# Rotary key rows placed in the spare rows of two low-rank blocks

**Trace summary.** One profiled execution on the slowest core, in us unless ns is written; L12 is line 12 of the kernel. 1 busy time (PEld: TensorE's weight loads), 2 busy tenths in 40 slices (PEclk: granted clock), 3 DMA queues, 4 the chain that ended last, 5 costly groups with the idle time before them and its releaser, 6 DMA issues. The chain is left out here.

```text
span 1251.8 us, 24804 instructions; the slowest of 8 cores (1241.2 to 1251.8 us)
## 1 busy us (share of the span) xinstructions
PE 1136.0 (91%) x11234; PEld 647.6 (52%) x11234; DVE 532.7 (43%) x845; ACT 309.5 (25%) x595; POOL 129.6 (10%) x62
## 2 busy tenths in 40 slices
PE   4478888999999999999999679997899999999985
PEld 1234446887877777787778546533222222222221
DVE  6757653657576666666665236112011111111112
ACT  3311114233333333333332223201121111111112
POOL 0411102211111111111111320000000000000000
PEclk9777777999999999999999869898899999999999
DMA  9999965245454545454546459799699999999996
GB/s 284 309 303 343 340 221 184 94 170 177 170 178 170 183 169 193 167 195 166 174 172 189 152 194 321 276 331 336 216 303 344 345 331 342 345 332 341 341 335 236
DMA packets 47809, 312.14 MB, mean 249 GB/s; under 512 B 5332, under 2 KB 5332, under 8 KB 15448
## 3 DMA queue, kind: packets, MB, share of 16 engines
q1 hardware_dynamic: 46840, 307.94, 72.5%
q10 hardware_dynamic: 864, 2.62, 0.7%
HBM read 309.49 MB, written 1.05 MB: 248 GB/s over the span
## 5 line engine op out<-in xcount | busy, mean ns | idle before, releaser
L710 DVE CUSTOM_DVE_ANT_0 work<-work,vec 128x2048 f32<-128x2048 f32 x96 | 240.3, 2510 | 50.1 <-DMA work<-in_w_mod 49.7
L1878 DVE SCALAR_TENSOR_TENSOR ff_conved<-ff_ut,vec,ff_conved 128x64 f32<-128x64 f32 x88 | 24.5, 278 | 311.5 <-ACT ff_conved L1806 311.0
L521 POOL TENSOR_TENSOR w_lo<-w_raw,w_hi 128x1024 fp32r<-128x1024 f32 x42 | 103.9, 2476 | 490.0 <-ACT w_hi L541 490.0
L1004 PE MATMUL bank<-h_hi,w_hi 128*128 128x512 f32 x272 | 117.8, 433 | 1.7 <-DVE z L703 1.7
L1004 PE MATMUL bank<-h_hi,w_lo 128*128 128x512 f32 x272 | 117.0, 430 | 0.1
L1004 PE MATMUL bank<-h_lo,w_hi 128*128 128x512 f32 x272 | 111.0, 408 | 0.0
L958 PE MATMUL bank<-z 64*64 64x64 f32 x3072 | 99.2, 219 | 0.7
L958 PEld LDWEIGHTS bank<-z 64*64 64x64 f32 x3072 | 94.5, 136 | 5.9 <-issue 5.9
L976 PE MATMUL bank<-piece,work 128*128 128x320 f32 x128 | 54.8, 590 | 38.3 <-DVE work L716 38.3
L885 DVE TENSOR_TENSOR z<-bank,con 128x512 f32<-128x512 f32 x40 | 27.7, 692 | 137.0 <-PE bank L958 137.0
L1727 PE MATMUL bank<-stream_h,ff_h 128*64 128x512 f32 x328 | 80.7, 614 | 1.9 <-DMA stream_h<-in_w_up 1.9
(11 more groups left out here) (291 smaller groups left out, 1481.6 us busy)
## 6 DMA issues: line engine op xcount, KB each, us to landing
work<-in_w_mod SPq DMA_DIRECT2D x96, 1024.0 KB, 7.4
stream_h<-in_w_up SPq DMA_DIRECT2D x41, 1024.0 KB, 24.0
work<-in_w_up SPq DMA_DIRECT2D x33, 1024.0 KB, 21.2
work<-in_w_down SPq DMA_DIRECT2D x22, 1024.0 KB, 31.3
w_raw<-in_w_in SPq DMA_DIRECT2D x42, 512.0 KB, 6.1
stream_h<-in_w_down SPq DMA_DIRECT2D x15, 1024.0 KB, 26.1
piece<-in_pieces SPq DMA_DIRECT2D x16, 896.0 KB, 10.3
stream_ring<-in_w_up SPq DMA_DIRECT2D x14, 1024.0 KB, 22.8
```

Of the source, the lines that this page charges most:

```text
L521: pool.tensor_tensor(m["w_lo"][:, u % 2, :], m["w_raw"][:, u % 2, :], m["w_hi"][:, u % 2, :].bitcast(F32), ALU.subtract).then_inc(s["lo_re ...
L710: dve.tensor_tensor_reduce(buf[:, u % MSLOTS, :], buf[:, u % MSLOTS, :], silu[:], 1.0, vec(m, "b_mod", c), ALU.mult, ALU.add, accum_out=m[ ...
L1004: mm = pe.matmul((b_k if j < 2 else b_v)[:], w[:, u % 2, i * P:(i + 1) * P], h[:, k_, :], start=k_ == 0 and n % 3 == 0, stop=k_ == KD - 1 ...
L1878: dve.scalar_tensor_tensor(out=conved[:, v, j % 4, :], in0=ut[:, v, j % 4, HALO - 1:N - 1], scalar=conv(n, 4 * v + 1), in1=conved[:, v, j ...
```

**Timings so far.**

- time, median of 3 runs: 1248.69 us (1245.59 to 1251.81)
- the profiled execution: its time, its span: 1253.62 us, 1251.8 us
- granted TensorE clock, mean (slowest core; die 0, die 1): 0.936; 0.957, 0.946
- TensorE matmul busy: 1136.0 us (91%)
- VectorE busy: 532.7 us (43%)
- ScalarE busy: 309.5 us (25%)
- GpSimd busy: 129.6 us (10%)
- read from memory: 309.49 MB, 248 GB/s over the span

**Reference program.**

```python
p = h @ w_in[l]
r, k, v, wd, ad, gd = jnp.split(p_shifted, [W, 2*W, 3*W, 3*W + 96, 3*W + 192], axis=-1)
w_log = -jax.nn.softplus(-(w0 + jnp.tanh(wd) @ w_decay_up)) - 0.5
a = jax.nn.sigmoid(a0 + ad @ w_iclr_up)
...
q_lat, kv_lat, k_rope = jnp.split(p, [512, 768], axis=-1)
k_rope = apply_rope(k_rope.astype(f32), cos, sin)
...
s = (einsum('bqhd,bkhd->bhqk', qn, k_nope) + einsum('bqhr,bkr->bhqk', qr, k_rope)) * scale
```

**Patch.** The 64 rotary columns move into the two groups of 32 zero columns. They come out of the first pass in rows 96 to 127 of `lat2` and `lat3`, the tanh leaves them out, and in the last round two small matmuls with a 32x32 identity put them into `b_k`, from where VectorE copies them. Stage 9 has only the eight query units, 48 products, spread by a table of its own, with the rounding of units placed at other points of ScalarE's order.

```diff
@@ -309,11 +309,13 @@
 
 SHARE = {"start": 10, "first": 8, "second": 3, "solve": 4, "solved": 5, "chain": 3, "end": 1}
 STAGE_PRODUCTS = 4 * UNIT_PRODUCTS
+LAST_SHARE = {"start": 4, "first": 4, "second": 1, "solve": 2, "solved": 3, "chain": 2, "end": 0}
 assert sum((SHARE["start"], 5 * SHARE["first"], 5 * SHARE["second"], SHARE["solve"], SHARE["solved"],
             (NCH - 1) * SHARE["chain"], SHARE["end"])) == STAGE_PRODUCTS
 KV_STAGES = NPAIR
 LAST_STAGE = NPAIR + 1
-UNITS_IN = 4 * KV_STAGES + 2 + KD // 2
+Q_UNITS = KD // 2
+UNITS_IN = 4 * KV_STAGES + Q_UNITS
 PAIR_MODS = (MODS - 2 * KD) // NPAIR
 
 
@@ -328,7 +330,7 @@
              "sq", "small_in", "gate_kept", "r", "norm", "decay_in", "sw_in", "sw", "L", "scan_x", "iclr_in", "a_in",
              "spread", "ss", "norm_root", "kk", "t2", "k2", "rk", "rk_sum", "b", "e_in", "e_ex", "e_inv", "rt", "ac", "kc", "bc", "bonus",
              "prod", "mt", "xtm", "xm", "x0", "xt0", "ak", "rbk", "tp", "t", "xp", "xtp", "xe", "xte", "tr", "tre",
-             "tu", "tu_a", "tu_d", "gt", "g", "r2", "hp", "st", "yp", "y", "q_kept", "q_turned", "lat_kept")
+             "tu", "tu_a", "tu_d", "gt", "g", "r2", "hp", "st", "yp", "y", "q_kept", "q_turned", "lat_kept", "rope_k")
 
     with nc.cleanup_on_exit(), ExitStack() as ctx:
         s = {n: nc.alloc_semaphore("mx_" + n) for n in names}
@@ -494,7 +496,7 @@
                 after = (2, 4, 5)
                 if p == NPAIR - 1:
                     units = list(range(stage_unit(LAST_STAGE, 4), UNITS_IN))
-                    after = (1, 3, 3)
+                    after = (1, 3, 5)
                 for n, u in enumerate(mods):
                     load_mod(u)
                     if n == 0 and p + 2 < NPAIR:
@@ -615,7 +617,8 @@
                 act.activation(own[:, n * OCOLS:(n + 1) * OCOLS], bank[3 + n][:, 0:OCOLS], ACT.Copy).then_inc(s["own"], 1)
             round_unit(stage_unit(1, 1))
             act.wait_ge(s["lat"], 1)
-            act.activation(lat2[:], lat2[:], ACT.Tanh).then_inc(s["lat_ready"], 1)
+
+            act.activation(lat2[0:P - QT], lat2[0:P - QT], ACT.Tanh).then_inc(s["lat_ready"], 1)
             squared_keys(0)
             act.wait_ge(s["latg"], 2)
             act.activation(latg[:], latg[:], ACT.Sigmoid).then_inc(s["latg_ready"], 1)
@@ -653,22 +656,22 @@
                 if ahead:
                     norm_root(q)
                     iclr_tanh(q)
+                if not ahead:
+                    round_unit(stage_unit(LAST_STAGE, 2))
                 level(1)
                 turned(1, AW[:, :, 0:CH])
-                round_unit(stage_unit(p + 2, 2))
+                round_unit(stage_unit(p + 2, 2 if ahead else 3))
                 level(2)
                 turned(2, Kt[:])
                 if ahead:
                     exponents(q)
+                else:
+                    round_unit(stage_unit(LAST_STAGE, 4))
                 level(3)
                 turned(3, Bt[:])
-                round_unit(stage_unit(p + 2, 3))
-                if not ahead:
-                    round_unit(stage_unit(LAST_STAGE, 4))
+                round_unit(stage_unit(p + 2, 3 if ahead else 5))
                 turned(4, AW[:, :, CH:P])
                 level(4)
-                if not ahead:
-                    round_unit(stage_unit(LAST_STAGE, 5))
                 act.wait_ge(s["tu"], 2 * p + 1)
                 act.activation(TU[:, 0:4, :], four(b_t[:]), ACT.Copy).then_inc(s["tu_a"], 1)
                 if not ahead:
@@ -679,8 +682,8 @@
                     act.activation(S[:, c + 1, :], src, ACT.Copy, scale=dCs[:, p % 2, c:c + 1]).then_inc(s["st"], 1)
                     if ahead and c == 2:
                         round_unit(stage_unit(p + 3, 0))
-                    if not ahead and c in (0, 2, 4):
-                        round_unit(stage_unit(LAST_STAGE, 7 + c // 2))
+                    if not ahead and c == 1:
+                        round_unit(stage_unit(LAST_STAGE, 7))
                 act.wait_ge(s["yp"], p + 1)
                 act.activation(y_out[:, p, :], b_x[:, 0:NT_OWN], ACT.Copy).then_inc(s["y"], 1)
                 if ahead:
@@ -731,8 +734,7 @@
                 if f < KV_STAGES:
                     shifted(k, b_k[:], 8 + f, "kv")
                 else:
-                    rows = (slice(0, P), HALF[0])[f - KV_STAGES]
-                    dve.tensor_copy(z[rows, (12, 14)[f - KV_STAGES], :], b_k[rows]).then_inc(s["lat_kept"], 1)
+                    dve.tensor_copy(z[:, 12, :], b_k[:]).then_inc(s["lat_kept"], 1)
 
             def values(f):
                 if f:
@@ -937,7 +939,11 @@
                     r_tile(q)
                     own_bonus(q)
                 sum_mod(next(mods))
-                keys(p + 2)
+                if p + 2 < LAST_STAGE:
+                    keys(p + 2)
+                else:
+                    dve.wait_ge(s["rope_k"], 1)
+                    dve.tensor_copy(z[HALF[0], 14, :], b_k[HALF[0]]).then_inc(s["lat_kept"], 1)
                 sum_mod(next(mods))
                 sum_mod(next(mods))
                 if p + 2 < LAST_STAGE:
@@ -982,21 +988,18 @@
 
             def product(f, x):
 
-                if f < LAST_STAGE or x < 2 * UNIT_PRODUCTS:
-                    j, n, per = x // UNIT_PRODUCTS, x % UNIT_PRODUCTS, UNIT_PRODUCTS
-                else:
-                    j, n, per = 2 + (x - 2 * UNIT_PRODUCTS) // 6, x % 6, 6
+                per = UNIT_PRODUCTS if f < LAST_STAGE else 6
+                j, n = x // per, x % per
                 u = stage_unit(f, j)
                 if n == 0:
                     pe.wait_ge(s["lo_ready"], u + 1)
-                if x % (2 * UNIT_PRODUCTS) == 0:
-                    if f < LAST_STAGE:
-                        pe.wait_ge(s["kv"], 2 * (f - 1) + 1 + x // (2 * UNIT_PRODUCTS))
-                    else:
-                        pe.wait_ge(s["lat_kept"], 1 + x // (2 * UNIT_PRODUCTS))
+                if f < LAST_STAGE and x % (2 * UNIT_PRODUCTS) == 0:
+                    pe.wait_ge(s["kv"], 2 * (f - 1) + 1 + x // (2 * UNIT_PRODUCTS))
+                if f == LAST_STAGE and x == 0:
+                    pe.wait_ge(s["lat_kept"], 2)
                 w, h = split(n % 3)
                 if per == 6:
-                    k_, i = 2 * (j - 2) + n // 3, n // 3
+                    k_, i = 2 * j + n // 3, n // 3
                     mm = pe.matmul(b_v[:], h[:, k_, OWN], w[:, u % 2, i * T:(i + 1) * T], start=k_ == 0 and n % 3 == 0,
                                    stop=k_ == KD - 1 and n % 3 == 2)
                 else:
@@ -1086,9 +1089,10 @@
 
                 def fill(gap):
 
-                    for x in range(done[0], done[0] + SHARE[gap]):
+                    share = SHARE[gap] if ahead else LAST_SHARE[gap]
+                    for x in range(done[0], done[0] + share):
                         product(p + 2, x)
-                    done[0] += SHARE[gap]
+                    done[0] += share
 
                 def after(name, i=0, n=1):
                     pe.wait_ge(s[name], p * n + (i + 1))
@@ -1135,6 +1139,13 @@
                 mm.then_inc(s["prod"], 1)
                 if ahead:
                     decay(q)
+                else:
+
+                    pe.wait_ge(s["lat_kept"], 1)
+                    for n, tile in enumerate((lat2, lat3)):
+                        mm = pe.matmul(b_k[n * QT:(n + 1) * QT], con(m, "ident")[P - QT:P, P - QT:P],
+                                       tile[P - QT:P, :], start=True, stop=True)
+                    mm.then_inc(s["rope_k"], 1)
                 fill("start")
                 if ahead:
                     small(q)
@@ -1933,14 +1944,14 @@
     w = a["w_in"][0]
     lo = [3072, 3168, 3264, 3520, 4032, 4288, 4352]
     mu = a["mu_shift"][0]
-    pad = zeros(D, 32)
-
-    pieces = np.concatenate([w[:, :1024], w[:, lo[2]:lo[3]], w[:, lo[0]:lo[1]], pad, w[:, lo[1]:lo[2]], pad,
+    rope_lo, rope_hi = w[:, lo[5]:lo[5] + 32], w[:, lo[5] + 32:]
+
+    pieces = np.concatenate([w[:, :1024], w[:, lo[2]:lo[3]], w[:, lo[0]:lo[1]], rope_lo, w[:, lo[1]:lo[2]], rope_hi,
                              w[:, 1024:1024 + P], w[:, 2048:2048 + P]], 1).reshape(KD, P, PIECE)
     parts = []
     for p in range(1, NPAIR):
         parts += [w[:, g * 1024 + p * P:g * 1024 + (p + 1) * P] for g in range(1, 3)]
-    parts += [w[:, lo[4]:lo[5]], w[:, lo[5]:], w[:, lo[5]:]]
+    parts += [w[:, lo[4]:lo[5]]]
     w_q_in = np.ascontiguousarray(w[:, lo[3]:lo[4]].reshape(KD // 2, 2, P, T).transpose(0, 2, 1, 3)).reshape(-1, P, UNIT)
     w_in = np.concatenate([units(np.concatenate(parts, 1), 8), w_q_in])
     z32 = np.zeros(32, np.float32)
```

**Outcome.** The kernel now needs 1.4% less time.

The kernel after takes 1231.4 us (median of 3 runs, 1230.8 to 1232.1), and the ratio to the kernel before is 0.9862, interval 0.9821 to 0.9902: 1.4% faster, about 17 us of 1248.7 us (12 to 22 us by the interval). The forecast was 25.5 us. The profiled execution took 1232.1 us, with a span of 1230.3 us on its slowest core, core 7 again. In some executions of any of these kernels one die runs at a lower granted clock and the time is some per cent longer; all times and ratios here are those of the other executions.

A forecast was written before the change was run, and what follows sets the result against it. The last round was taken to be bound by waits for query units, not matmul capacity. Savings of 11.5 + 12 + 3.5 us less 1.5 us gave 25.5 us, all reaching the end: 1223 us, between 1214 and 1236 us.

The forecast's parts named there:

- the last round waits and isn't short of matmul capacity: Last of eight rounds: TensorE busy only 67.00 of 84.40 us, waiting on query units that come late with two buffers.
- The removed matmul time: Levels of the last round: 48 rotary products at 0.24 us each no longer run, saving 11.5 us.
- The idle time: Last round: spreading the query units shrinks TensorE's idle time from 17.4 to about 5 us, saving 12 us.
- The higher clock in the tail: Tail of the last round: running at the high clock gives another 3 to 4 us.
- The round as a whole: Last round: savings of 11.5, 12 and 3.5 us less 1.5 us of new work, 25.5 us in sum.
- I expect the whole amount to reach the end: Behind the last round: attention and feed-forward, loads included, start when it ends, so all 25.5 us reach the end.
- the way to the other side: Last round: half filling idles TensorE, clock falls to 1.2 GHz, query weights come late; near 1257 us; slower: chance 0.01.
- The rotary turn: Last round: two small matmuls of 512 columns turn the rotary rows, costing about 1.5 us.

**Why the prediction was right and where it was wrong.**

The main cause of the measured outcome: the last of the eight rounds got 23 us shorter (median of the cores 82.5 to 59.2 us), since two units of weights no longer pass through it and the other eight are spread over all of it; and about 8 us were lost again directly behind it on four of the eight cores, because the load of the query weights lost its lead. From the end of the round to the scores these four took 37 to 39 us, where all took 29 to 30 us before. The time of the kernel, which goes by the slowest core, fell by 17 us.

Point by point:

- That the last round waits and isn't short of matmul capacity was right. With 46 of the 48 rotary products left out of the kernel before, and all else kept, the round fell by only 6.4 us, and TensorE still waited 15.5 us for remainders on core 7. Dropping the two units without spreading the rest gave 14.1 us, the spreading 9.2 us more.
- The removed matmul time was put at 11.5 us. That is what TensorE's busy time loses by it, but not what it is worth by itself: the products stood in the levels, the five dependent steps of the round's first part. Up to the first query product TensorE had been idle for none of 30.1 us; without the rotary products it was idle for 2.8 of 22.6 us. The part behind the levels stayed almost as long (28.4 to 27.5 us).
- The idle time was the term most in error: from 17.4 to about 5 us, so 12 us. The row it was read from runs 1.9 us beyond the round's end; the round itself had 16.2 us idle on core 7. It shrank to 10.4 us, by 5.8 us. One wait of 7.28 us at the end of the levels was left, for a unit whose load stood in the queue behind modulation loads. With the last unit loads put ahead, that wait was 1.5 us on five of eight cores and the round 52.9 us.
- The higher clock in the tail was put at 3 to 4 us, with no row behind the figure. TensorE's busy time in the round fell by 18.1 us on core 7 (67.4 to 49.3). With 11.5 us of products gone and 1.05 us of new work, the rest, about 7.7 us by my estimate, is the clock, 0.86 in the round before and 0.94 after.
- The round as a whole was forecast 25.5 us shorter and got 23.3 us shorter. That it came so close is partly luck: 6 us too much for the idle time and 4 us too little for the clock nearly cancelled.
- The step that failed: "I expect the whole amount to reach the end". The loads do not all start when the round ends. Those of the query weights lie over the modulation buffers, start when the last modulation row is summed, and had been hidden under the round's slow tail. The lead shrank from 13.7 to 0.6 us on core 7. The core then waited 1.86 us for the data, and the clock granted to TensorE was 0.55 over the next 12.7 us, so that 64 matmuls took 12.7 us instead of 7.2. The clock was the larger part of the 8.5 us by which this stretch grew on that core. I had named the late query weights only as a part of the way to the other side, and not priced them in the likeliest case.
- That this is the cause was shown by moving the last three modulation sums ahead in VectorE's order and nothing else: the wait went away on all cores, the query matmuls took 7.2 us on all, the stretch 29.2 to 30.1 us, and the ratio to the kernel before was 0.9786, where the kernel after beside it had 0.9893.
- The rotary turn was rightly small: put at 1.5 us, with no row behind that either, its matmul instructions (four, not two) took 1.05 us.

The sum for core 7, slowest in both: its round began 6.4 us earlier, was 23.9 us shorter, the stretch to the scores 8.5 us longer and all behind it 0.3 us longer: 21.5 us, from 1251.8 to 1230.3. The 6.4 us are mostly variation of the first pass on that core and not the change: over the eight cores the median start of the round moved from 655.3 to 653.0 us.

**What to carry to other kernels.**

A stage that gets shorter takes away the time under which the loads of the next stage were hidden: before forecasting that a gain reaches the end, look for what the next stage reads first, when its load is issued, and what that issue waits for. In a queue that serves several streams in order, a load with a free buffer is late when one without a buffer stands ahead of it. Work used as filling is worth less than its own time where it covers gaps between dependent steps, which open when it is gone. And before moving work into an idle stretch of an engine, see whether that stretch is still idle once the other repair is made.

**What the runs showed of the hardware.**

A wait of 1.1 to 2.5 us for a load, right before a run of matmuls, cost much more than its length. In three traces (two of the kernel after, one of it with the unit loads earlier), all 11 cores that waited took 11.6 to 13.5 us for 64 query matmuls, and all 13 that didn't took 7.2 us. The short waits of the stretch ahead (3.06 us for ScalarE) were there on both kinds of core. Core 7's granted clock was 0.50 at 716 to 720 us, about 0.92 in the next 8 us, and 0.50 from 728 to 740 us; TensorE was busy for 2.1 of the 4 us from 724 to 728, in which it waited, and all the time from there on.

VectorE and GpSimd got in each other's way. On core 7 of the kernel after, the four modulation sums of the last round that started while GpSimd was computing a remainder took 3.8 to 4.4 us on VectorE, the other four 2.3 us each. One of each kind, with the remainder under the first:

```profile
679.73 2.35 POOL L523 TENSOR_TENSOR w_lo<-w_raw,w_hi 128x1024 fp32r<-128x1024 f32 x1 [3.58 <-ACT w_hi L543]
...
679.82 4.40 DVE L713 CUSTOM_DVE_ANT_0 work<-work,vec 128x2048 f32<-128x2048 f32 x1
685.63 2.34 DVE L713 CUSTOM_DVE_ANT_0 work<-work,vec 128x2048 f32<-128x2048 f32 x1
```

Neighbouring cores seem not to be independent in their loads. The load of the query weights took 10.5 us on core 0, which read 382 GB/s in the 11 us ahead of its query matmuls, and 14.0 us on core 7 (276 GB/s in 13 us, with 0.88 of its transfer engines busy). In both traces of the kernel after the core that issued it later in its own time was the late one of every pair, 8 of 8. The Trainium skill, "HBM Reference", Specifications (TRN2), says that the two cores of a domain share its bandwidth, and that a core streaming alone gets more than its share. That agrees with these numbers as far as they go; no run here streamed from one core alone.
